# Two ends of a feed-forward stage rearranged: banks, draining engine, order of the turns and of the splits

## The diff under test

Attention to feed-forward (`mix_out`): TensorE computes three half tiles of the first feed-forward products (one of them cut in two around a turn) before it needs the last turned block, where it computed two. ScalarE casts turned block 5 ahead of the squares of row block 7.

Front of the feed-forward: the sixteen down products of the first hidden tile go to four PSUM banks (4 to 7), not two, and are copied out by ScalarE (`keep_down`), not VectorE; VectorE makes the fourth activation sum in that time. VectorE's first low part (`first_low`) comes ahead of the rest of sum 2.

End of the feed-forward: the last down weights lie in `xl7`, no longer needed there, and are split ahead of time. The last down products wait for two more banks and use four. The projection weights and `p` are now split in high and low, the embedding product is three matmuls per term in place of one float32 matmul, GpSimd makes the low parts in pieces of 512 columns, and ScalarE no longer waits for these ahead of its norms. VectorE makes the low part of `p` between its last additions. The gains and row blocks of the final stage are put at another place and loaded after the last down products of the tile before.

```diff
--- before.py
+++ after.py
@@ -206,10 +206,10 @@
         ple_h = [at("ple_h0", [P, 4, D], B0, F32R), at("ple_h1", [P, 4, D], S0 + SLOT, F32R)]
...
         p_stage = at("p_stage", [P, KT, D], O0)
-        p_t = at("p_t", [P, 2, SEQ], Z0 + 32768)
-        w_ple_proj = at("w_ple_proj", [P, 2, D], W0)
-        gain9 = [at(f"gain9_{s}", [P, D], A0 + s * 4096) for s in range(2)]
-        rows9 = [at(f"rows9_{s}", [P, D], A0 + 8192 + s * 4096) for s in range(2)]
+        w_ple_proj, proj_l = at("w_ple_proj", [P, 4, HALF], W0), at("proj_l", [P, 4, HALF], W0, F32R)
+        p_h = at("p_h", [P, 2, SEQ], Z0 + 32768, F32R)
+        gain9 = [at(f"gain9_{s}", [P, D], S0 + s * 4096) for s in range(2)]
+        rows9 = [at(f"rows9_{s}", [P, D], S0 + 8192 + s * 4096) for s in range(2)]
         act9h = [at(f"act9h_{s}", [P, KT, P], A0 + 16384 + s * 8192, F32R) for s in range(2)]
...
         out_row = [at(f"out_row{s}", [P, D], O0 + s * 4096) for s in range(2)]
@@ -2100,19 +2100,30 @@
                     turn(j - 2)
-            part = lambda t, c: channel_part(wh[0], wl[0], t, CHUNKS2, c, 2 * t, (xh7, xl7))
+            def part(slot, t, c, bank, ks=range(KT)):
+                cols, (c0, cn) = slice(t * P, (t + 1) * P), CHUNKS2[c]
+                for k in ks:
+                    for m, (h, x) in enumerate(((wh, xh7), (wl, xh7), (wh, xl7))):
+                        ins = nc.tensor.matmul(PS[:, bank, 0:cn], h[slot][:, k, cols], x[:, k, c0:c0 + cn],
+                                               start=k == 0 and m == 0, stop=k == KT - 1 and m == 2)
+                return ins
             pe.wait_ge(unit_ready, U_FFN + 1)
...
             pe.wait_ge(dense_left, Y7 + 7)
-            part(1, 1)
+            part(0, 1, 1, 3)
+            pe.wait_ge(dense_left, Y7 + 8)
+            part(0, 0, 1, 1, range(4))
             turn(NX - 2)
-            pe.wait_ge(dense_left, Y7 + 8)
-            part(0, 1)
+            part(0, 0, 1, 1, range(4, KT))
             turn(NX - 1)
+            pe.wait_ge(unit_ready, U_FFN + 2)
+            pe.wait_ge(attn_half_left, NX)
+            part(1, 0, 1, 5)
             pe.wait_ge(part_lo, N7 + NX)
-            part(0, 0).then_inc(ff_tile, 1)
-            part(1, 0).then_inc(ff_tile, 1)
-            pe.wait_ge(attn_half_left, NX)
+            part(0, 0, 0, 0).then_inc(ff_tile, 1)
+            part(0, 1, 0, 2).then_inc(ff_tile, 1)
+            part(1, 0, 0, 4).then_inc(ff_tile, 1)
...
             def high(j):
@@ -2138,10 +2149,12 @@
                 after(act, turned, j - 1, N7)
...
                 nc.scalar.activation(stat[:, 1:2], stat[:, 0:1], ACT.Sqrt, scale=1 / D, bias=RMS_EPS).then_inc(y7_std, 1)
+                if j == NX - 1:
+                    high(j - 2)
                 act.wait_ge(h3_done, j + 1)
...
                 nc.scalar.activation(stat[:, 17:18], stat[:, 16:17], ACT.Sqrt, scale=1 / D, bias=RMS_EPS).then_inc(h3_std, 1)
-                if j >= 2:
+                if 2 <= j < NX - 1:
                     high(j - 2)
...
                     act.wait_ge(w_low, NX)
@@ -2220,9 +2233,28 @@
                   lambda: (sum_h[3], sum_l[3]), lambda: (sum_h[4], sum_l[4]), lambda: act_part(1, 1))
...
-        def dn_place(n, by_rows=False):
-            return divmod(n, 2) if by_rows else (n % NX, n // NX)
+        LAST = FPAIRS - 1
+        def dn_place(p, n):
+            return divmod(n, 2) if isinstance(p, int) and p == LAST else (n % NX, n // NX)
+        def dn_bank(p, n):
+            return 4 + (n + 2) % 4 if isinstance(p, int) and p in (0, LAST) else 6 + n % 2
+        def dn_weights(p, half):
+            if isinstance(p, int) and p == LAST:
+                return xh7_last(half), xl7_last(half)
+            cols = slice(half * HALF, (half + 1) * HALF)
+            return dnh[:, cols], dnl[:, cols]
+        def xh7_last(half):
+            return xl7[:, 4 + half, 0:HALF]
+        def xl7_last(half):
+            return xl7[:, 6 + half, 0:HALF]
...
             return i * 7 + (OPS0 + o + 1)
@@ -2276,10 +2308,10 @@
                 hi, lo = ring(o)
...
-            def down_low(count, half):
-                pool.wait_ge(w_high, count)
-                cols = slice(half * HALF, (half + 1) * HALF)
-                nc.gpsimd.tensor_tensor(dnl[:, cols], dn_raw[:, cols], dnh[:, cols].bitcast(F32), ALU.subtract).then_inc(w_low, 1)
+            def down_low(p, half):
+                pool.wait_ge(w_high, p * 2 + (DN0 + half + 1))
+                hi, lo = dn_weights(p, half)
+                nc.gpsimd.tensor_tensor(lo, dn_raw[:, half * HALF:(half + 1) * HALF], hi.bitcast(F32), ALU.subtract).then_inc(w_low, 1)
...
                 pool.wait_ge(raw_ready, pair_raw(i))
@@ -2300,36 +2332,50 @@
                 pool.wait_ge(pool_own.sem, term_at(i, 4))
...
                     low(i, o)
-                down_low(i * 2 + (DN0 + 5), 0)
+                down_low(i + 2, 0)
                 if not last:
                     first_operands(i + 1)
-                down_low(i * 2 + (DN0 + 6), 1)
-            down_low(DN0 + 1, 0)
-            down_low(DN0 + 2, 1)
+                down_low(i + 2, 1)
+            down_low(0, 0)
+            down_low(0, 1)
             first_operands(0)
-            down_low(DN0 + 3, 0)
-            down_low(DN0 + 4, 1)
+            down_low(1, 0)
+            down_low(1, 1)
             body(0)
...
             body(FPAIRS - 3, True)
+            pool.wait_ge(w_high, DN0 + 2 * FPAIRS + 1)
+            for n in range(4):
+                ins = nc.gpsimd.tensor_tensor(proj_l[:, n, :], w_ple_proj[:, n, :], proj_h[:, n, :].bitcast(F32), ALU.subtract)
+            ins.then_inc(w_low, 1)
             for q in range(4):
-                ple_low(pool, nc.gpsimd, q).then_inc(matrix_lo, 1)
+                pool.wait_ge(matrix_hi, M9 + q + 1)
+                for n in range(4):
+                    x, y, z = (t[q // 2][:, 2 * (q % 2) + n // 2, n % 2 * HALF:n % 2 * HALF + HALF] for t in (ple_l, ple_raw, ple_h))
+                    ins = nc.gpsimd.tensor_tensor(x, y, z.bitcast(F32), ALU.subtract)
+                ins.then_inc(matrix_lo, 1)
+        proj_h = xl7[:, 0:4, 0:HALF]
+        p_l = xl7[:, 0:4, HALF:]
...
-            def down(p, n, by_rows=False):
-                j, half = dn_place(n, by_rows)
+            def down(p, n):
+                j, half = dn_place(p, n)
                 pe.wait_ge(w_low, p * 2 + (DN0 + half + 1))
                 pe.wait_ge(ff_lo, p * 2 + (1 + j // 4))
-                pe.wait_ge(dn_left, p * HALVES + (n + 1))
-                cols, rows = slice(half * HALF, (half + 1) * HALF), slice(j * P, (j + 1) * P)
-                products([(ffh[:, rows], ffl[:, rows], dnh[:, cols], dnl[:, cols])], [(0, HALF)],
-                         lambda c, cn: PS[:, 6 + n % 2, :]).then_inc(dn_tile, 1)
+                if dn_bank(p, 0) == dn_bank(p, 2):
+                    pe.wait_ge(dn_left, p * HALVES + (n + 1))
+                else:
+                    pe.wait_ge(dn_left, p * HALVES + max(n - 1, 1))
+                rows = slice(j * P, (j + 1) * P)
+                products([(ffh[:, rows], ffl[:, rows]) + dn_weights(p, half)], [(0, HALF)],
+                         lambda c, cn: PS[:, dn_bank(p, n), :]).then_inc(dn_tile, 1)
...
                 (sh, sl), (mh, ml) = ring(o), ACT_OF[o]()
@@ -2349,6 +2395,8 @@
                         pe.wait_ge(combined, comb_at(i - 1, {0: 1, 1: 2, 3: 4, 4: 5, 5: 6, 6: 8}[o]))
...
                         pe.wait_ge(matrix_lo, {1: 3, 3: 3, 4: 3, 5: 4}[o])
+                    if first and o == 5:
+                        pe.wait_ge(dn_left, HALVES + 2)
                     half_product(o, 0)
...
                         down(i + 1, n)
@@ -2358,10 +2406,9 @@
                         down(i + 1, n)
...
-            pe.wait_ge(unit_ready, U_FFN + 2)
-            classic(1, 0, 4)
             pe.wait_ge(silu_done, 1)
             classic(1, 1, 0)
+            pe.wait_ge(combined, 1)
             for n in range(HALVES):
...
             pe.wait_ge(combined, 2)
@@ -2371,8 +2418,10 @@
                 body(r + 1)
...
             turn_p(pe)
+            pe.wait_ge(dn_left, LAST * HALVES + 2)
+            pe.wait_ge(combined, comb_at(FPAIRS - 3, 8))
             for n in range(HALVES):
-                down(FPAIRS - 1, n, True)
+                down(LAST, n)
...
@@ -2390,8 +2439,14 @@
...
                 act.wait_ge(raw_f_ready, p * 16 + (DN_RAW0 + 16))
-                cols = slice(half * HALF, (half + 1) * HALF)
-                nc.scalar.copy(dnh[:, cols], dn_raw[:, cols]).then_inc(w_high, 1)
+                nc.scalar.copy(dn_weights(p, half)[0], dn_raw[:, half * HALF:(half + 1) * HALF]).then_inc(w_high, 1)
+            def keep_down(first, last):
+                for n in range(first, last):
+                    j, half = dn_place(0, n)
+                    act.wait_ge(dn_tile, n + 1)
+                    nc.scalar.copy(ff_acc[:, j, half * HALF:(half + 1) * HALF], PS[:, dn_bank(0, n), :]).then_inc(dn_left, 1)
...
```

(86 more changed lines are left out.)

## The program it belongs to

```python
x = first_block(...)                     # conformer mixer, then gated linear attention, two layer norms
# second_block, for one layer:
z = rms_norm(h, g_mix_pre) @ w_in        # -> q, k, v, forget logits, pool channels
a = forgetting_attention(q, k, v, log_f); m = multiscale_pool(u, w_pool, pool_scale)
mix = concatenate([rms_norm(a, g_attn_grp), rms_norm(m, g_pool_grp)], axis=-1)
h = h + rms_norm(mix @ w_out, g_mix_post)
hn = rms_norm(h, g_ffn_pre)
ff = (silu(hn @ w_ffn_gate) * (hn @ w_ffn_up)) @ w_ffn_down
h = h + rms_norm(ff, g_ffn_post)
e = rms_norm(p @ w_ple_proj, g_ple)
h = h + sigmoid(h @ w_ple_gate) * e
```

## The kernel as it stood

| what | value |
|---|---|
| median of 3 runs | 2274.03 us (2272.31 to 2277.42) |
| profiled execution | 2274.58 us, span 2272.7 us |
| TensorE (PE) busy | 2173.4 us, 96% |
| VectorE (DVE) busy | 1297.9 us, 57% |
| ScalarE (ACT) busy | 798.0 us, 35% |
| GpSimd (POOL) busy | 1031.0 us, 45% |
| granted TensorE clock, mean | 0.988 |
| PE's share of the chain that ended last | 79% |

### Its profile

How to read it: one execution, slowest core, us unless ns; L and a number is a source line. 1 busy time by engine, 2 the same in 40 slices (tenths; PEclk the granted TensorE clock), 3 DMA queues, 4 the chain that set the end, 5 groups by cost and what they waited for, 6 DMA issues and landing times.

```text
span 2272.7 us, 31424 instructions
## 1 busy us (share of the span) xinstructions
PE 2173.4 (96%) x12124; PEld 1865.1 (82%) x12124; DVE 1297.9 (57%) x1676; ACT 798.0 (35%) x1296; POOL 1031.0 (45%) x704
## 2 busy tenths in 40 slices
PE   7999979999999999999999989989999999999798
PEld 6999967899998888888886668768888888888576
DVE  1899988710038975740015655676666665666553
ACT  3444543111138762221125754312222222222343
POOL 1789941052237646032285631145555555555300
PEclk9999999999999999999999999999999999999999
DMA  4111113321100023221201023101111111112221
GB/s 134 56 38 38 58 56 103 103 69 37 38 20 1 1 75 129 85 72 40 112 14 68 1 75 111 56 28 56 47 46 55 48 53 56 55 55 89 106 75 47
DMA packets 110603, 136.62 MB, mean 60 GB/s; under 512 B 6976, under 2 KB 92608, under 8 KB 110366
## 3 DMA queue, kind: packets, MB, share of 16 engines
q1 hardware_dynamic: 110494, 135.08, 18.0%
HBM read 118.26 MB, written 16.81 MB: 59 GB/s over the span
## 4 chain that ended last, share of the span: by engine, by line
PE 79%; DVE 9%; POOL 4%; ACT 3%; issue 3%; DMA 1%; SPq 0%; POOLq 0%; DVEq 0%; ACTq 0%
PE PS L354 47%; PE PS L2338 17%; PE PS L1724 3%; PE PS L394 2%; POOL side_sum L534 2%; PE PS L1735 1%; PE PS L1764 1%; DVE att L1236 1%; PE PS L383 1%; PE PS L2633 1%; PE PS L1444 1%; PE PS L1777 1%; DVE arg_b L1227 1%; DVE arg_a L1227 1%; DVE decay L1212 1%
## 5 line engine op out<-in xcount | busy, mean ns | idle before, releaser
L2512 DVE TENSOR_TENSOR ff_acc<-ff_acc,PS 128x512 f32<-128x512 f32 x336 | 227.6, 686 | 192.7 <-PE PS L354 192.0
L354 PE MATMUL PS<-xh,wh 128*128 128x352 f32 (+2 forms) x992 | 307.5, 341 | 7.5 <-DVE xl L449 4.0
L354 PE MATMUL PS<-xl,wh 128*128 128x352 f32 (+2 forms) x992 | 305.4, 339 | 0.0
L354 PE MATMUL PS<-xh,wl 128*128 128x352 f32 (+2 forms) x992 | 304.6, 338 | 0.0
L354 PE MATMUL PS<-wh,xh 128*128 128x256 f32 (+1 forms) x784 | 229.9, 318 | 4.4 <-DVE wl L343 2.7
L2277 POOL TENSOR_TENSOR xl<-raw,xh 128x512 fp32r<-128x512 f32 x120 | 168.3, 1410 | 143.1 <-ACT xh L2389 143.1
L354 PE MATMUL PS<-wl,xh 128*128 128x256 f32 (+1 forms) x784 | 228.8, 317 | 0.0
L354 PE MATMUL PS<-wh,xl 128*128 128x256 f32 (+1 forms) x784 | 228.2, 316 | 0.0
L577 DVE SCALAR_TENSOR_TENSOR PS<-glu,conv_vec,PS 128x1040 f32<-128x1040 f32 x184 | 225.8, 1299 | 0.8
L354 PEld LDWEIGHTS PS<-xh,wh 128*128 128x128 f32 x992 | 185.3, 190 | 17.8 <-issue 5.8
L354 PEld LDWEIGHTS PS<-xl,wh 128*128 128x128 f32 x992 | 185.0, 189 | 10.0
(11 more groups left out here) (379 smaller groups left out, 4889.8 us busy)
## 6 DMA issues: line engine op xcount, KB each, us to landing
h_rows<-rows SPq DMA_DIRECT2D x24, 512.0 KB, 2.6
rows<-h_rows SPq DMA_DIRECT2D x24, 512.0 KB, 3.3
dn_raw<-in_w_ffn_down_dram SPq DMA_DIRECT2D x22, 512.0 KB, 3.5
raw<-in_gla_w_in_dram SPq DMA_DIRECT2D x10, 1024.0 KB, 5.1
raw<-in_w_ffn_gate_dram SPq DMA_DIRECT2D x20, 512.0 KB, 3.7
raw<-in_w_ffn_up_dram SPq DMA_DIRECT2D x20, 512.0 KB, 4.8
raw<-in_conv_w_in_dram SPq DMA_DIRECT2D x16, 512.0 KB, 4.7
raw<-in_w_in_dram SPq DMA_DIRECT2D x8, 1024.0 KB, 5.5
```

The lines of the kernel that those rows point to most:

```text
L354: last = nc.tensor.matmul(out_of(c, cn), s, x[:, c0:c0 + cn], start=n == 0 and m == 0, stop=n == len(terms) - 1 and m == 2)
L2512: ins = nc.vector.tensor_tensor(x, x, PS[:, 6 + n % 2, :], ALU.add)
```

## On the chip

Change in run time: -1.5%.

| what | before | after |
|---|---|---|
| median | 2273.23 us (4 runs, 2272.31 to 2277.42) | 2239.97 us (4 runs, 2235.88 to 2245.60) |
| ratio | | 0.9852, 95% interval 0.9822 to 0.9881 |
| span of the profiled execution | 2272.7 us | 2241.8 us |
| mean granted clock | 0.988 | 0.991 |
| PE / DVE / ACT / POOL busy | 2173.4 / 1297.9 / 798.0 / 1031.0 us | 2158.0 / 1291.3 / 807.9 / 1041.3 us |

33.3 us less by the medians, 30.9 us by the two profiled spans. TensorE is busy 15.4 us less (a matmul takes longer at the lower clock, and the embedding products are shorter now), and the part of its span in which it is not busy fell from 99.3 to 83.8 us, 15.5 us less. The other engines' busy times move by 10 us or so.

What follows compares the result with a forecast made beforehand. The prediction took TensorE to bound the kernel almost everywhere, at full clock, except at the two ends of the feed-forward stage. Front 19 us plus end 14 us made 33 us off: 2241 us, from 2229 to 2256.

Steps and rivals of the forecast that it cites:

- Two more half tiles ahead of the last turns: Front, last output product to first two feed-forward pairs: half tiles ahead of the waits, block 5 cast earlier, 9 us off.
- Four banks with ScalarE draining: Front, first down products: four banks and ScalarE draining in place of a drain through two banks, 2 us off.
- The wait for the fourth sum: Front, first pair: fourth sum made during the down products; 7 of 8.4 us off, and 1 for the clock.
- The gate products 8 us earlier: End: last down weights split early, norm not waiting for GpSimd splits, four banks; gate products start 8 us earlier.
- Gate products 1 us: End: 32 gate products that took 10.08 us would take 7.3 at full clock; 1 us of that comes back.
- embeddings 5 us: End: an embedding of 3.43 us becomes twelve matmuls, 2.7 us; seven times 0.7, 5 us.
- The way to the other side: ScalarE's and GpSimd's added work holds TensorE up, lowering its clock; gain given back, near 2279 us; slower 0.02.

## Afterwards

### Why the prediction was right, and where its terms were off

The forecast was a gain of 33 us, 2241 us; measured were 33.3 us by the medians, 2239.97 us. The main cause is that TensorE, on the chain for 79% of the span, waits less at three places around the feed-forward stage: 5.3 us (2.9 + 2.4) at the last two turns became nothing, 8.4 us in pair 0 became 2.7 us, and 11.6 us between ScalarE's copy of pair 19 and the first gate product became 7.6 us; the lower clock behind the first two waits and 5 us of shorter embedding products come on top. Each part put back alone made the kernel clearly slower: with the turns and first products as before it took 2253.1 us, with the drain and the fourth sum as before 2251.9 us, with the end as before 2257.0 us. The three losses add to 42 us, more than 33, but single runs of the changed kernel alone range over 10 us (2235.9 to 2245.6); the traces, cut at common marks, give steadier sizes.

**Two more half tiles ahead of the last turns, 9 us forecast.** Between the last output product and the first down product the forecast counted 9.7 us of waits and lower clock. The stretch became 8.9 us shorter (54.9 to 46.0 us) and now is 192 matmuls of 0.227 us and two turns without a gap. The mechanism is right; the term mixed two things. With the old order put into the changed kernel the stretch was 51.8 us with the old waits but at full clock. So 5.8 us are waits, and 3.1 us a clock that was lower in the one traced execution before the change and did not come behind the same waits with the old order put back.

**Four banks with ScalarE draining, 2 us forecast.** This step failed. The sixteen tiles of the first down products do end sooner, 11.8 us against 14.5 us, but TensorE then waits 2.7 us in pair 0, for VectorE's low part of the activations. With two banks in place of four and nothing else changed, that wait was gone, and from the first down product to ScalarE's copy of pair 1 it took 49.4 us, against 49.6 us with four banks at the same clock. The banks are worth nothing here. That ScalarE drains leaves VectorE free to make the fourth sum in that time; no run takes the one without the other.

**The wait for the fourth sum, 8 us forecast with its clock.** TensorE waited 8.4 us in pair 0 because VectorE came late to that sum. Right: from the first down product to the copy of pair 1 59.9 us became 51.2 us, and 59.5 us with this part put back. The 8.4 us hole is gone, and 2.7 us of another is left: ScalarE casts the high part of the fourth sum only after six down tiles, VectorE's remaining operations of that sum take 3.27 us each beside GpSimd in place of 2.29 us, and VectorE's low part of the activations stands behind them. The lower clock behind this smaller wait came in three traced executions (50.9 to 51.2 us) and not in two (49.6 us).

**The gate products 8 us earlier.** The forecast gave this to early last down weights, a norm that does not wait for GpSimd's splits, and four banks. Mis-sized: 4.7 us (57.8 to 53.1 us), and 5.5 to 6.6 us in three variants with the same end. The last of the last down products starts 3.4 us sooner (40.8 us behind the copy of pair 19, not 44.2 us), and the 2.4 us for which TensorE waited for the low part of its weights are gone; no run takes these weights or the four banks of this end by themselves. What the forecast had wrong is the work in between. It put GpSimd's splits as time on GpSimd alone. Beside them VectorE's first low part took 1.74 us in place of 0.68 us and the product behind it 1.76 us, both in the chain; the residual took 2.18 us in place of 1.23 us, but ended 1.8 us ahead of the embedding product that the chain runs through. That first embedding product is in no term of the forecast: TensorE, after waiting 2.7 us for the last additions, made it at the lower clock, 5.47 us in place of 2.72 us, and the turn and ScalarE's squares stood behind it. ScalarE then began the cast that the gate products need 1.3 us after the turn had ended, where it was 0.04 us before the change.

ScalarE's norm behind GpSimd's splits is a wait that counts: with it put back the stretch from the copy of pair 19 to the end is 178.0 us against 174.0 us, 2.7 us of it ahead of the gate products. The small pieces are no part of the gain; they avoid a loss that the early splits would bring. With 2048 columns the gate products start 5.6 us later, while before the change those VectorE operations ran ahead of the splits, at 0.69 us each.

**Gate products 1 us, embeddings 5 us.** Right: the first 32 gate products took 9.11 us in place of 10.08 us, and the rest to the end 111.8 us in place of 116.9 us. An embedding took 2.72 us in place of 3.43 us, seven times.

**The way to the other side.** It was that ScalarE's and GpSimd's longer lists hold TensorE up long enough to lower its clock and give all back. Both effects are in the trace, but small: a wait of 2.7 us in pair 0 with a clock of 0.84 in the 10 us behind, and the slow first embedding.

The sum came out closer than its terms. The traces show 28.3 us in the stretches that the change touches (8.9 + 8.7 + 4.7 + 6.0), against 33 forecast for them, and 2.6 us in front of them, in unchanged code, whose length moves from execution to execution. That the two totals agree within 1 us is in part luck.

### What to carry to other kernels

When the bottleneck engine waits at a stage's border, move work of its own that is ready ahead of the wait, and move another engine's work (here VectorE's fourth sum) into a time in which a third engine (here ScalarE) can do its routine job. Faster draining is worth nothing while the next product waits for something else: ask what ends that next wait before counting it. Cut GpSimd's operations short where VectorE operations with two SBUF inputs are on the critical path (here 1.74 us beside pieces of 512 columns, 3.79 us beside pieces of 2048), and take the sizes from traces cut at common marks when the clock makes totals move by some us.

### What the runs showed of the hardware

- VectorE operations with two SBUF inputs (128x512, 0.68 us alone) took 3.79 and 5.04 us beside GpSimd pieces of 4.7 us, and 1.74 and 1.76 us beside pieces of 1.45 us. Additions with one input in PSUM were not slowed: twelve took 7.29 us, 0.61 us each, beside the same GpSimd work. The Trainium skill, page "SBUF — State Buffer", section "SBUF: two separate sides", says that the pair of ports that VectorE and GpSimd share is "an exclusive lock, not a bandwidth split", held for a whole instruction; the traces agree, with each of these four slowed operations ending 0.55 us behind a GpSimd piece.
- Behind the same wait of the same code a lower clock stood in one traced execution and none in another. Between the last turns the 24 matmuls took 7.08 us before and 5.47 us with the old order in the changed kernel; with the front of the changed kernel unchanged, the stretch to the copy of pair 1 was 51.2 us at a mean clock of 0.97 and 49.6 us at 1.00, with the same wait of TensorE in it. Where it falls the engine goes from 2.4 to 1.2 GHz: 0.43 us from matmul to matmul, in place of 0.227 us. The Trainium skill, page "TensorE: Matmul & The Clock Gate", section "What's actually happening", says that the number of slow matmuls at a kernel's start varies from run to run of one kernel; these pairs show such a variation in the middle of a kernel.
